# Triangular blocks inverted by substitution on VectorE, float32r queries, spread modulation, ScalarE tables placed by hand

### What is the reference?

```python
mod = silu(c) @ ada_w + ada_b                       # shift1, scale1, gate1, shift2, scale2, gate2
h = rms_norm(x, norm1_gain) * (1 + scale1) + shift1
dn_qkv, dn_a, dn_b, dn_z, sw_q, sw_k, sw_v, g_dn, g_sw = split(h @ w_in)
dq, dk, dv = silu(conv(dn_qkv))                     # q and k normalised by their length
log_decay = -exp(dn_a_log) * softplus(dn_a + dn_dt_bias); beta = sigmoid(dn_b)
# per chunk and head
lower = where(strict, (k * beta) @ k.T * gam, 0)
t_inv = triangular_solve(eye + lower, eye, lower=True, unit_diagonal=True)
u = t_inv @ (v * beta);  w = t_inv @ (k * beta * exp(g))
# scan: v_new = u - w @ S;  o = q_dec @ S + a_qk @ v_new;  S = S * exp(gl) + k_dec.T @ v_new
merged = sigmoid(g_dn) * (o_dn @ w_dn_up) + sigmoid(g_sw) * (o_sw @ w_swa_up)
x = x + gate1 * (merged @ w_out)
h2 = rms_norm(x, norm2_gain) * (1 + scale2) + shift2
q = h2 @ w_q; s = q . sub_keys; top 16 of each half; top 16 of the 256 sums   # queries
x = x + gate2 * sum(softmax(top) * gelu(u_emb[e] . h2) * v_emb[e])
```

### What was edited?

The matrix of a tile is no longer inverted by doubling from size 1. All eight tiles' matrices L are made first. Their 32x32 diagonal blocks (128 of them: 32 tile-heads, 4 each) go to DRAM and come back with one block in each partition; VectorE inverts all of them at once by forward substitution; inverse and transpose go to DRAM and back into the diagonal places of X and XT. Two merges (32 to 64, 64 to 128) then follow on TensorE.

```diff
-        level = [masks[:, (3 + s) * P:(4 + s) * P] for s in range(LEVELS)]
+BLOCK = 32
+BLOCKS = P // BLOCK
+MERGES = 2
...
+            sp.wait_ge(L_done, TILES)
+            for b in range(BLOCKS):
+                sp.dma_start(d_blocks[:, b].rearrange("a i j -> i a j"),
+                             diagonal(L_all, b)).then_inc(solve_moved, 16)
+            sp.wait_ge(solve_moved, 64)
+            sp.dma_start(blocks[:].rearrange("p i j -> p (i j)"), d_blocks.rearrange("a b i j -> (a b) (i j)")).then_inc(solve_moved, 16)
...
+            sp.wait_ge(solve_done, 1)
+            sp.dma_start(d_solveT.rearrange("a b i j -> (a b) (i j)"), solveT[:].rearrange("p i j -> p (i j)")).then_inc(solve_moved, 16)
+            sp.dma_start(d_solve.rearrange("a b i j -> (a b) (i j)"), solve[:].rearrange("p i j -> p (i j)")).then_inc(solve_moved, 16)
+            sp.wait_ge(zeros, 3)
+            sp.wait_ge(solve_moved, 112)
+            for d_x, x, x_in_place in ((d_solveT, XT_all, invT_in), (d_solve, X_all, inv_in)):
+                for b in range(BLOCKS):
+                    sp.dma_start(diagonal(x, b), d_x[:, b].rearrange("a i j -> i a j")).then_inc(x_in_place, 16)
...
+            def solve_blocks():
+
+                me.wait()
+                dve.wait_ge(solve_moved, 80)
+                for j in range(BLOCK - 1):
+                    r, shape = BLOCK - 1 - j, [P, BLOCK - 1 - j, j + 1]
+                    o = outer[:, 0:r * (j + 1)].rearrange("p (i c) -> p i c", c=j + 1)
+                    rest = solve[:, j + 1:BLOCK, 0:j + 1]
+                    me.mark(dve.tensor_tensor(o, blocks[:, j + 1:BLOCK, j:j + 1].to_broadcast(shape), solve[:, j:j + 1, 0:j + 1].to_broadcast(shape), ALU.mult))
+                    me.wait()
+                    me.mark(dve.tensor_tensor(rest, rest, o, ALU.subtract))
+                    me.wait()
+                dve.tensor_copy(solveT[:], solve[:].rearrange("p i j -> p j i")).then_inc(solve_done, 1)
```

TensorE's program for one batch loses the levels and gets the merges. Before and after:

```diff
-                for s in range(1, LEVELS):
-                    for w, t in enumerate(tiles):
-                        pe.wait_ge(low_ready, low_count(t, s))
-                        if s == 1:
-                            pe.wait_ge(x0_done, t + 1)
-                        else:
-                            pe.wait_ge(lv_x, level_count(t, s - 1))
-                            each_head(2 * w + 1, lambda h, o: pe.transpose(o, XT[w][:, h], ident))
-                        each_head(2 * w, lambda h, o: mul(o, low[s % 2][w][:, h], XT[w][:, h])).then_inc(lv_s, 1)
-                    for w, t in enumerate(tiles):
-                        pe.wait_ge(lv_t1, level_count(t, s))
-                        each_head(2 * w + 1, lambda h, o: mul(o, X[w][:, h], t1[w][:, h])).then_inc(lv_p, 1)
-                    for f in between[tiles[0]].get(s, ()):
-                        f()
+                pe.wait_ge(invT_in, 64)
                 for w, t in enumerate(tiles):
+                    each_head(2 * w, lambda h, o: mul(o, L[t][:, h], XT[t][:, h])).then_inc(lv_s, 1)
+                fill[0]()
+                pe.wait_ge(inv_in, 64)
+                for w, t in enumerate(tiles):
                     pe.wait_ge(vb_done, t + 1)
+                    pe.wait_ge(lv_t1, merge_count(t, 1))
+                    each_head(2 * w + 1, lambda h, o: mul(o, X[t][:, h], t1[w][:, h])).then_inc(lv_p, 1)
+                fill[1]()
+                for w, t in enumerate(tiles):
+                    pe.wait_ge(lv_x, merge_count(t, 1))
+                    each_head(2 * w + 1, lambda h, o: pe.transpose(o, XT[t][:, h], ident))
+                    each_head(2 * w, lambda h, o: mul(o, L[t][:, h], XT[t][:, h])).then_inc(lv_s, 1)
+                fill[2]()
+                for w, t in enumerate(tiles):
+                    pe.wait_ge(lv_t1, merge_count(t, 2))
+                    each_head(2 * w + 1, lambda h, o: mul(o, X[t][:, h], t1[w][:, h])).then_inc(lv_p, 1)
+                fill[3]()
```

Key transposes, gate sums, rows of exponents and Gram products are moved ahead, among the second half of the key and value blocks and the core's own projections; the gate blocks, attention scores and value transposes are put behind them, where the blocks are away for the substitution:

```diff
+            swa_scores(0)
+            swa_scores(1)
+            own_block(5, wg[1], 7, 3)
+            q_turn()
+            own_block(6, wg[2], 0, 4)
...
+            own_block(7, wg[3], 7, 8, first_values)
```

The queries become three float32r products with h2 as the stationary operand, after a split of the weights on ScalarE (high part) and VectorE (low part), and are transposed back:

```diff
-                        mm = pe.matmul(ps[:, 4 + b, j * P:(j + 1) * P], wq[k // 4][:, k % 4, n * P:(n + 1) * P], h2T[:, k],
-                                       start=(k == 4 and j == 0), stop=(k == 3 and j == 3))
+                return exact3(ps[:, 4 + b, :].rearrange("p (a n) -> p a n", a=2), h2hi[:, k], h2lo[:, k], wq_piece(i, b), low,
+                              i == 0, i == DC - 1)
...
+                    mm = pe.transpose(ps[:, 4 + b, j * P:(j + 1) * P], qrow[:, b % 2, j * P:(j + 1) * P], ident)
```

The 32 late slabs of the modulation are loaded in pairs into three double buffers, from the start of the key and value stage on (before: one at a time into three buffers, after the own projections). ScalarE's tables are loaded at fixed places, with one set for logarithm and exponential:

```diff
+            act.preload_act_table_set("natural_log_exp_and_others")
...
+            act.preload_act_table_set("silu_and_others")
...
+            act.preload_act_table_set("sigmoid_and_others")
...
+            act.preload_act_table_set("gelu_and_others")
```

More of the change, by code:

```diff
@@ L83, in batch_of, with merge_count, late_before, late_loads @@
             return b[0], len(b), b.index(t)
-def level_count(t, s):
+def merge_count(t, s):
     first, n, w = batch_of(t)
[L89 to L95, removed]
+    return MERGES * first + (s - 1) * n + w + 1
+def late_before(p):
+    return max((i for i in range(p) if LATE_SLAB[i] == LATE_SLAB[p]), default=None)
+def late_loads(p):
+    return 1 + 2 * LATE_SLAB[:p + 1].count(LATE_SLAB[p])
 def before(t):
@@ L165, in block_kernel, with late_row @@
         silcb = at("silcb", [P, D], O + 192.125)
-        lateada = [XH[:, 2 * b:2 * b + 2, 256:768] for b in range(3)]
+        lateada = [[XH[:, 4 * b:4 * b + 4, 256 * i:256 * i + 256] for b in range(2)] for i in range(3)]
+        def late_row(x):
+            return x.rearrange("p (a n) -> p a n", a=4)
         wsw = at("wsw", [P, 2, DC, P], O + 64)
@@ L190, in head @@
             return x[:, h // 2, h % 2, :]
[L193 to L206, removed]
+        L_all = at("L_all", [P, TILES * H, P], O + 144)
+        L = [L_all[:, H * t:H * t + H] for t in range(TILES)]
+        gm = L
+        XT_all = at("XT_all", [P, TILES * H, P], O + 32)
+        X_all = at("X_all", [P, TILES * H, P], O + 72)
@@ new lines, in block_kernel @@
+        XT = [XT_all[:, H * t:H * t + H] for t in range(TILES)]
+        X = [X_all[:, H * t:H * t + H] for t in range(TILES)]
+        solve = at("solve", [P, BLOCK, BLOCK], O + 64)
+        blocks = at("blocks", [P, BLOCK, BLOCK], O + 68)
+        solveT = at("solveT", [P, BLOCK, BLOCK], O + 68)
+        outer = masks[:, 3 * P:5 * P]
+        d_blocks, d_solve, d_solveT = [nc.dram_tensor(f"scratch_{n}", [TILES * H, BLOCKS, BLOCK, BLOCK], F32, kind="Internal").ap()
+                                       for n in ("blocks", "solve", "solveT")]
@@ new lines, in diagonal, with work, kept @@
+        def diagonal(x, b):
+            r = slice(BLOCK * b, BLOCK * (b + 1))
+            return x[r, :, r]
+        def work(name, kb):
+            return [at(f"{name}{w}", [P, H, P], O + kb + 2 * w) for w in range(3)]
+        vb, kbe, t1 = [work(n, kb) for n, kb in (("vb", 48), ("kbe", 54), ("t1", 96))]
+        def kept(name, kb):
+            return [at(f"{name}{t}", [P, H, P], O + kb + 2 * t) for t in range(TILES)]
+        wT, ktok, u = [kept(n, kb) for n, kb in (("wT", 112), ("ktok", 128), ("u", 144))]
@@ L417, in own, with late_pair @@
                 sp.dma_start(dst[:], a["w_own"][b:b + n].rearrange("m p k n -> p m k n")).then_inc(own_in[i] if i < 4 else ada1_in[i - 4], 16)
+            def late_pair(p):
+                if late_before(p) is not None:
+                    sp.wait_ge(ada_dot, ADA_EARLY + 2 * late_before(p) + 2)
+                for b in range(2):
+                    sp.dma_start(lateada[LATE_SLAB[p]][b], late_row(ada[:, ADA_EARLY + 2 * p + b])).then_inc(w_in[LATE_SLAB[p]], 16)
+            sp.wait_ge(rstd_ready, 2)
+            sp.wait_ge(h_lo, 2 * DC)
+            for p in range(3):
+                late_pair(p)
             sp.wait_ge(kv_mm, KV + 2)
@@ new lines, in _ @@
+            sp.wait_ge(zeros, 3)
[3 more added lines that the diff above has]
+                    sp.dma_start(diagonal(x, b), d_x[:, b].rearrange("a i j -> i a j")).then_inc(x_in_place, 16)
+            late_pair(9)
+            sp.wait_ge(own_mm, 10)
+            sp.dma_start(ogain, a["p_ogain"]).then_inc(late_in, 16)
+            for p in range(10, ADA_LATE // 2):
+                late_pair(p)
@@ L523, in _ @@
             pool.wait_ge(exps_ready, 1)
-            for w, t in enumerate(BATCHES[0]):
-                e_diag(w, t)
+            pool.wait_ge(own_mm, 8)
+            pool.wait_ge(solve_done, 1)
+            for t in BATCHES[0]:
+                key_scales(t)
             own_diag()
             norm_gain()
[L528 to L537, removed]
-                    for w, t in enumerate(tiles):
-                        low_level(w, t, s)
-                for s in range(2, LEVELS):
-                    for w, t in enumerate(tiles):
```

(173 more changed lines are left out.)

627 lines of the change are left out of this document (322 added, 305 removed).

### What did one profiled run look like?

One profiled execution on the slowest core, in us unless ns is written; L12 is line 12 of the kernel. 1 busy time (PEld: TensorE's weight loads), 2 busy tenths in 40 slices (PEclk: granted clock), 3 DMA queues, 4 the chain that ended last, 5 costly groups with the idle time before them and its releaser, 6 DMA issues.

```text
span 996.6 us, 11596 instructions; the slowest of 8 cores (976.5 to 996.6 us)
## 1 busy us (share of the span) xinstructions
PE 887.2 (89%) x4401; PEld 680.1 (68%) x4401; DVE 669.2 (67%) x1088; ACT 493.3 (49%) x769; POOL 136.9 (14%) x96
## 2 busy tenths in 40 slices
PE   6098999999898989987989999988899997888995
PEld 2086788647797979735966666655588886765764
DVE  2897693106956963321199773799998995777786
ACT  3144201673554433223244454555587884666675
POOL 0170000019719637000000000000000000000000
PEclk9599999899999989997898888999988999899998
DMA  8930147401352645099289999755589999999991
GB/s 266 323 126 1 43 168 256 166 4 64 89 186 65 178 118 169 7 320 338 99 256 293 264 270 264 214 170 169 172 274 335 327 326 269 313 315 308 315 322 58
DMA packets 44523, 204.80 MB, mean 205 GB/s; under 512 B 3250, under 2 KB 7986, under 8 KB 26932
## 3 DMA queue, kind: packets, MB, share of 16 engines
q1 hardware_dynamic: 44468, 204.07, 65.9%
HBM read 203.53 MB, written 0.52 MB: 205 GB/s over the span
## 4 chain that ended last, share of the span: by engine, by line
PE 56%; DVE 19%; DMA 17%; ACT 5%; issue 1%; POOL 1%; SPq 0%; DVEq 0%; ACTq 0%
DMA raw<-in_v 12%; PE ps L665 10%; PE ps L565 8%; PE ps L566 8%; PE ps L567 8%; PE ps L931 6%; PE ps L671 4%; PE ps L877 3%; DMA ada<-in_adaT 3%; DVE low_part L1587 3%; DVE hot L1693 2%; PE ps L946 2%; PE ps L863 2%; DMA XH<-in_adaT 1%; DVE XH L1299 1%
## 5 line engine op out<-in xcount | busy, mean ns | idle before, releaser
L1587 DVE TENSOR_TENSOR low_part<-raw,high_part 128x1024 fp32r<-128x1024 f32 x212 | 251.6, 1221 | 91.9 <-ACT high_part L1225 90.8
L1225 ACT ACTIVATE high_part<-raw 128x1024 fp32r<-128x1024 f32 x212 | 217.2, 1060 | 84.9 <-DMA raw<-in_v 53.9
L565 PE MATMUL ps<-high_part,wthl 128*128 128x512 f32 x256 | 104.9, 410 | 19.6 <-DVE low_part L1587 19.1
L566 PE MATMUL ps<-low_part,wthl 128*128 128x512 f32 x256 | 101.9, 398 | 0.0
L567 PE MATMUL ps<-high_part,wthl 128*128 128x512 f32 x256 | 101.7, 397 | 0.0
L931 PE MATMUL ps<-raw,h2T 128*128 128x512 f32 x176 | 92.6, 653 | 0.0
L565 PE MATMUL ps<-high_part,h2hi 128*128 128x512 f32 x168 | 80.2, 477 | 3.0 <-DVE low_part L1587 3.0
L565 PEld LDWEIGHTS ps<-high_part,wthl 128*128 128x128 f32 x256 | 49.2, 192 | 41.3 <-DVE low_part L1587 19.7
L565 PE MATMUL ps<-hhi,whi 128*128 128x512 f32 x128 | 51.9, 406 | 26.0 <-DVE hlo L1327 26.0
L1232 ACT ACTIVATE actg<-ps 128x512 f32<-128x512 f32 x32 | 36.8, 1148 | 70.2 <-PE ps L931 59.8
L567 PE MATMUL ps<-high_part,h2lo 128*128 128x512 f32 x168 | 70.1, 417 | 0.0
(11 more groups left out here) (310 smaller groups left out, 1608.2 us busy)
## 6 DMA issues: line engine op xcount, KB each, us to landing
raw<-in_u SPq DMA_DIRECT2D x64, 1024.0 KB, 6.4
raw<-in_v SPq DMA_DIRECT2D x64, 1024.0 KB, 26.3
XH<-in_adaT SPq DMA_DIRECT2D x32, 512.0 KB, 5.2
wg<-in_w_own SPq DMA_DIRECT2D x4, 2048.0 KB, 10.6
wq<-in_w_q SPq DMA_DIRECT2D x2, 4096.0 KB, 35.7
ada<-in_adaT SPq DMA_DIRECT2D x3, 2048.0 KB, 22.2
XH<-in_xT SPq DMA_DIRECT2D x2, 2048.0 KB, 14.1
wraw<-in_w_kv SPq DMA_DIRECT2D x4, 1024.0 KB, 17.4
```

The source lines that it names most:

```text
L565: pe.matmul(o, wh, xh, start=start, stop=False)
L566: pe.matmul(o, wh, xl, start=False, stop=False)
L1225: act.activation(high_of(n).rearrange("p a n -> p (a n)"), raw_of(n).rearrange("p a n -> p (a n)"), ACT.Copy).then_inc(part_high, 1)
L1587: dve.tensor_tensor(low_of(i), raw_of(i), high_of(i).bitcast(F32), ALU.subtract).then_inc(low_dve, 1)
```

### What were the times without the change?

| what | before |
|---|---|
| time, median of 3 runs | 993.49 us (992.53 to 993.93) |
| the profiled execution's own time | 998.21 us |
| span of its slowest core | 996.6 us (cores 976.5 to 996.6) |
| TensorE busy | 887.2 us, 89% |
| VectorE busy | 669.2 us, 67% |
| ScalarE busy | 493.3 us, 49% |
| GpSimd busy | 136.9 us, 14% |
| DMA | 204.80 MB, mean 205 GB/s; 3250 of 44,523 packets under 512 B |
| chain that ended last | PE 56%, DVE 19%, DMA 17%, ACT 5% |

### What did the forecast say?

TensorE was taken to bound the kernel where the change acts. About 80 us from the inversion, 5 us from queries and 5 us from table loads gave 993.5 - 90 = 904, with new waits 908 us, range 888 to 938.

### What happened to the run time?

Run time went down by 9.5%.

| what | before | after |
|---|---|---|
| time, median | 993.71 us (992.53 to 994.22, 4 runs) | 900.98 us (897.08 to 943.98, 4 runs) |
| ratio to before | 1 | 0.9054, 95% interval 0.8982 to 0.9126 |
| profiled execution | 998.21 us | 897.08 us |
| TensorE busy | 887.2 us | 782.9 us |
| VectorE busy | 669.2 us | 674.4 us |

The ratios here leave out slower executions such as the one of 943.98 us, with a granted clock of 0.86 on four cores. The change takes 92.7 us off.

What follows compares the result with a forecast made beforehand.

Steps and rivals of the forecast that it cites:

- TensorE is the bound around the change: Where the change acts, TensorE binds: busy 56.2 of 60 us in 240 to 300 us, 70.4 of 75 in 345 to 420.
- 93 us of TensorE work disappear: Inversion of the triangular matrices: 13 groups fewer for each of 8 tiles, at 0.89 us a group, 93 us off the path.
- A new serial chain of 45 us, 10 to 15 us of it uncovered: Substitution 20 us plus DRAM transfers 25 us, against some 40 us of other TensorE work; TensorE idle about 10 to 15 us.
- Net gain of the new inversion about 80 us: Inversion stage: removed TensorE work of 93 us, less idle time of 10 to 15 us, gains about 80 us.
- Queries in float32r win 5 us: Query products: 96 in float32r take 22 us against about 33 us before; with 3.5 us of transposes back, 5 us won.
- Four table loads of 1.28 us, 5 us: ScalarE table loads of 1.28 us on the path fall away some four times, 5 us won.
- The expert stage stays: The expert stage was expected to be left as it is, with no gain or loss.
- The allowance of 4 us for new waits in the denser middle: Some new waits in the denser middle of the kernel, raising the sum from 904 to 908 us.
- The forecast's route to a slower kernel: Block transfers: 12,288 small pieces each holding a DMA engine over 0.15 us take 115 us, ending near 1000 us; slower 0.04.
- the forecast's smaller terms: Outside the inversion: float32r queries 5 us won, table loads 5 us won, new waits in the denser middle 4 us lost.

### Why was the prediction right, and where its terms missed?

The forecast was 908 us in a range of 888 to 938 us; measured were 900.98 us. **The main cause of the gain is TensorE's time for the products and transposes of the doubling levels.** When repeated products and transposes worth 88.9 us of TensorE time were put back into the changed kernel, with nothing else, it took 971.0 us instead of 889.8 us: 81.2 of the 99.8 us that the change gains on that chip come back (90 of 109 us by the ratios to the kernel before). By the start of the up-projections, which comes ahead of the expert stages and their changing clock, it is 77.2 us, or 0.87 us for each us on TensorE. The change removes 74.6 us of such work, less than was put back, so by this measure it explains some 65 us of the 89.3 us gained by then. The rest was not isolated.

- **TensorE is the bound around the change: right.** With the added work TensorE was busy for 154.4 of 155 us among the merges, and the first up-projection came 77.2 us later. Had most of the gain come from shorter waits between engines, from the masks taken off GpSimd or from the better spread late modulation, the repeats would have found idle time. They found 7 us. What these three add beside it was not tested one by one.
- **93 us of TensorE work disappear: mis-sized.** The forecast took each of 13 groups of four per tile at 0.89 us. That is the price of four products; four transposes take 0.44 us, since a float32 product is two instructions and a transpose one. Removed are 8 groups of products and 5 of transposes per tile: 8 x (8 x 0.89 + 5 x 0.44) = 74.6 us at the full clock. TensorE's busy time up to the first up-projections fell from 355 to 360 us (of the first 412) to 278 to 284 us (of the first 328, by core).
- **A new serial chain of 45 us, 10 to 15 us of it uncovered: the sizes were low, the idle time right.** From the last block matrix (193.4 us) to the first merge (248.6 us) it took 55 us on the slowest core: 10.4 us out and in, 22.9 us of steps (estimate 20), then about 21.5 us until the blocks were in place, in which a pair of late slabs and VectorE's sums stood ahead of the write. TensorE had 48 us of other work rather than 40 and waited 6 to 7.5 us there, plus 7.2 us among the merges, 15 us in all on the core with the longer wait. Without the 31 steps the merges began 10.1 us earlier.
- **Net gain of the new inversion about 80 us: 89 us measured at the up-projections.** The sum had 93 too high by 18 and left out that the removed levels had waits too: TensorE stood idle for 13 to 20 us of 240 to 420 us in the kernel before, by core, and the sum charged the new idle time without crediting the old. Two errors of opposite sign nearly cancelled, which was luck. What makes up the rest of the 89 us (clock, order of work in the first 220 us, the late modulation) was not isolated.
- **Queries in float32r win 5 us: this step failed; they win nothing.** With the float32 queries back the kernel took 893.3 us against 889.8 us, within the scatter, and on cores with the full clock it reached the experts 1.3 us sooner (71.0 against 72.3 us from the output projection). The products do shrink from 28.8 to 22 us (the 33 us of the sum were read at a reduced clock). The forecast's own terms (33 less 22 less 3.5) give 7.5 us and not the 5 that it wrote, and it left the preparation of the operands out. The saving goes to a low part of the weights on VectorE and the high parts on ScalarE, which delay the second norm by 0.7 us, to the split of h2 ahead of the first product (1.3 us), to 2.3 us of low parts of expert rows that VectorE now makes after the scores, and to the transposes back with their copies between queries and scores.
- **Four table loads of 1.28 us, 5 us: the loads are there, but on the slowest cores half of them was covered.** With every load left to the compiler the way from the up-projections to the experts took 5.0 us longer in the median, at a lower clock for part of it. Two loads ahead of the up-projection of the delta rule's output cost 4 us on cores whose output projection doesn't wait for its weights (2.6 us of loads, and 1.5 us because TensorE's clock was at the lower level behind the pause). On the slowest cores they cost nothing: there the change waits for the weights instead, and the output projection ended 32.8 to 33.7 us after the delta rule, with automatic loads 31.6 to 32.5 us. The two loads ahead of the second norm made it 1.8 us longer. The Trainium skill (ScalarE: Activation LUTs, "What ACT_TABLE_LOAD costs") puts a switch at about 1283 ns for the load and another 1380 ns for a drain. The trace agrees on the load (1.28 us) and shows no drain here: the loads start 0.01 to 0.02 us after the instruction before them.
- **The expert stage stays: right at a like clock.** Its first part took 255.8 us before (third chip, clock 0.92) and 256.1 us after (second chip, clock 0.91). In the two executions profiled on the first chip the experts took 8.4 us less after the change, at a higher clock; that part of the measured gain was not in the forecast, and no run ties it to the change.
- **The allowance of 4 us for new waits in the denser middle** was not needed. One new wait came where nothing was foreseen: the weights of the output projection are only requested once the last product of the delta rule is done and take 13 to 17 us to land. TensorE stands up to 6.3 us idle for them, which it never did before, and on the cores with the long wait the output projection then takes 16.2 us instead of 13.3 us.

The forecast's route to a slower kernel, small pieces holding the DMA engines, did not come about: 12,528 more packets under 512 B passed, and the four transfers out of the block matrices landed in 3.5 us.

### What carries over to other kernels?

Price a transpose and a product apart before multiplying by their number. When work is taken out of a stage, credit the waits that go with it as well as charging the new ones. Ahead of a faster product form, look at what prepares its operands: the splits of weights and h2 took 2.0 of the 7 us that the faster products saved, before the first of them ran. Look at what a wait hides before crediting a shorter path to it: two table loads taken off a path that then waits for weights won nothing on the slowest cores. A buffer shared with the result of a long section can be what TensorE really waits for, rather than that result: here the masked scores are written into memory that holds the inverted blocks.

### What did the runs show of the hardware?

The first expert stage runs the same instructions on all cores, but in one execution of the changed kernel, on the second chip, six cores took 238.2 to 238.3 us and two 256 us. Core 3, full clock (the 2.4 GHz level throughout):

```profile
418.00:656.30 238.30, 225.39 (x1006) 157.65 (x1005) 212.67 (x424) 146.93 (x191) 0.00 (x0) 1.00 0.77 263
```

Core 0 of the same execution took 256.1 us at 0.91. These 17.8 us are more than the forecast's smaller terms (5, 5 and 4 us) together, so the end of a run is no measure for 5 us; the starts of stages are, where their clock is alike. Below the full clock core 0 stood between the two levels of 1.2 and 2.4 GHz, not at the lower one. Core 0 in the query stage:

```profile
380.00:385.00 5.00, 5.00 (x23) 4.14 (x23) 4.74 (x4) 3.85 (x5) 0.00 (x0) 1.00 0.99 347
385.00:390.00 5.00, 5.00 (x22) 4.10 (x21) 0.00 (x0) 1.66 (x4) 0.00 (x0) 0.82 0.36 128
390.00:395.00 5.00, 5.00 (x28) 4.48 (x27) 1.38 (x2) 1.14 (x2) 0.00 (x0) 0.81 0.01 3
```

TensorE was busy without a gap before and after the clock went from 1.00 to 0.81, so idleness did not cause it. The Trainium skill (TensorE: Matmul & The Clock Gate, Part 1) tells of a peak-current limiter that holds a whole die at 13/16 of the clock under dense products. The 0.81 of these rows agrees with that figure; that two cores of this die (0 and 1) were at 0.81 to 0.83 there and two (2 and 3) at 1.00 does not agree with "whole", and why was not tested.
